# Eleven row slots in place of fifteen, and four more query weight pieces held for a layer

### Which function is being tuned?

```python
def peer_ffn(x, w_q, sub_keys, u_tab, v_tab):
    ...
    q = (xf @ w_q).reshape(t, PEER_HEADS, 2, PEER_DKEY // 2)
    scores = jnp.einsum('thpd,hpnd->thpn', q, sub_keys).astype(jnp.float32)
    s_top, i_top = lax.top_k(scores, PEER_TOPK)
    ...
    def block(args):
        x_blk, idx_blk, g_blk = args
        hid = jax.nn.gelu(jnp.einsum('td,thkd->thk', x_blk, u_tab[idx_blk]), approximate=False)
        coef = (g_blk * hid.astype(jnp.float32)).astype(x_blk.dtype)
        return jnp.einsum('thk,thkd->td', coef, v_tab[idx_blk])
    ...
def reference(...):
    for l in range(DEPTH):
        n = rms_norm(h, attn_norm[l])
        proj = n @ w_in[l]
        ...
        h = h + mixed @ w_out[l]
        h = h + peer_ffn(rms_norm(h, ffn_norm[l]), peer_wq[l], peer_keys[l], peer_u[l], peer_v[l])
    return h
```

### Which lines change?

The ring of gathered rows has 11 slots instead of 15, and the freed 16 KB per partition hold the four pieces 1, 3, 5 and 7 of the second half of `wq`. The last four held slots serve first as the buffer `keys_out` of the prologue, which lay in the ring; so they are kept out of the early loads of weights, and their first load waits until the prologue's copies out of that buffer have ended. `PLAN` is unchanged.

```diff
-SLOTS = 15
-HELD = (('wq', 0, 0), ('wq', 0, 2), ('wq', 0, 4), ('wq', 0, 6), ('wq', 1, 0), ('wq', 1, 2), ('wq', 1, 4), ('wq', 1, 6))
+SLOTS = 11
+HELD = (('wq', 0, 0), ('wq', 0, 2), ('wq', 0, 4), ('wq', 0, 6), ('wq', 1, 0), ('wq', 1, 2), ('wq', 1, 4), ('wq', 1, 6),
+        ('wq', 1, 1), ('wq', 1, 3), ('wq', 1, 5), ('wq', 1, 7))
+LATE = 4
...
         elif i < EARLY:
-            b = i % (WSLOTS + len(HELD))
+            b = i % (WSLOTS + len(HELD) - LATE)
...
-        bucket_of, bias_of, bias_wide, sketch, keys_out = ring[:, 8576:9600], ring[:, 9600:9604], ring[:, 9664:10176], ring[:, 10240:10896], ring[:, 11008:15104]
-        sT_first, xs_first, gates_w, gates_in = ring[:, 1408:2176], ring[:, 2176:2436], ring[:, 15104:15168], ring[:, 15168:15176]
+        bucket_of, bias_of, bias_wide, sketch, keys_out = ring[:, 8576:9600], ring[:, 9600:9604], ring[:, 9664:10176], ring[:, 10240:10896], held[:, (len(HELD) - LATE) * PIECE:len(HELD) * PIECE]
+        sT_first, xs_first, gates_w, gates_in = ring[:, 1408:2176], ring[:, 2176:2436], ring[:, 11008:11072], ring[:, 11072:11080]
...
                 b, last = LOADS[i]
+                if last is None and b >= WSLOTS + len(HELD) - LATE:
+                    sp.wait_ge(pro_scr, 16 * 7)
                 if last is not None:
                     sp.wait_ge(w_used, last + 1)
```

### What does the profiler show before the change?

The page is one execution under the profiler, slowest core; times in us unless marked ns, Lnnn a source line. Parts: engine busy times, 40 slices in busy tenths (PEclk is TensorE's granted clock), DMA queues, the critical chain, the costliest instruction groups (busy, mean ns, idle before and its releaser), DMA issues.

```text
span 3203.8 us, 29548 instructions
## 1 busy us (share of the span) xinstructions
PE 2018.5 (63%) x8998; PEld 931.6 (29%) x8998; DVE 2238.3 (70%) x5005; ACT 827.7 (26%) x2504; POOL 2009.3 (63%) x2085
## 2 busy tenths in 40 slices
PE   8884685977845574867663666696674567521424
PEld 4532431434312331334221332143331333100001
DVE  4489878687688868686568877766678866568240
ACT  3312313132323223113231231413322331310211
POOL 2035566657677766657557765756757776677675
PEclk9797787887977788888786777798785778765658
DMA  9389899999999999999999999999999999999998
GB/s 311 110 332 403 296 403 409 408 409 395 406 409 393 403 409 409 409 409 409 407 409 392 389 396 409 409 408 409 407 409 400 384 407 409 409 409 409 408 409 348
DMA packets 346892, 1247.17 MB, mean 389 GB/s; under 512 B 40578, under 2 KB 40648, under 8 KB 345456
## 3 DMA queue, kind: packets, MB, share of 16 engines
q0 software_dynamic: 295744, 1075.38, 84.9%
q1 hardware_dynamic: 48368, 158.69, 12.9%
q10 hardware_dynamic: 2624, 11.21, 0.9%
HBM read 1238.94 MB, written 6.20 MB: 389 GB/s over the span
## 4 chain that ended last, share of the span: by engine, by line
DMA 36%; DVE 20%; PE 17%; POOL 17%; issue 8%; ACT 2%; DVEq 0%; POOLq 0%; ACTq 0%
DMA ring<-in_peer_u,idxU 18%; POOL ring L511 17%; DMA ring<-in_peer_v,idxR 17%; DVE ring L1336 10%; PE accs L951 7%; PE work L968 4%; PE work L937 3%; DMA wring<-in_w_out 1%; DVE arena L1384 1%; PE work L1117 1%; PE work L928 1%; PE n2U L1247 0%; ACT arena L547 0%; DVE proj L1348 0%; DVE proj L1383 0%
## 5 line engine op out<-in xcount | busy, mean ns | idle before, releaser
L1336 DVE CUSTOM_DVE_ANT_0 ring<-ring,n2U 128x1024 f32<-128x1024 f32 x1024 | 1214.7, 1219 | 506.7 <-DMA ring<-in_peer_u,idxU 492.5
L511 POOL DMA_INDIRECT ring<-in_peer_u,idxU x1024 | 988.4, 965 | 683.1 <-issue 251.8
L511 POOL DMA_INDIRECT ring<-in_peer_v,idxR x1024 | 1004.7, 981 | 473.0 <-issue 255.0
L951 PE MATMUL accs<-ring,wv 128*32 128x512 f32 x4096 | 731.3, 850 | 782.6 <-DMA ring<-in_peer_v,idxR 758.6
L968 PE MATMUL work<-wring,nT 128*128 128x449 f32 (+1 forms) x1040 | 486.7, 598 | 55.1 <-DMA wring<-in_w_out 21.5
L951 PEld LDWEIGHTS accs<-ring,wv 128*32 128x32 f32 x4096 | 151.6, 137 | 1268.0 <-issue 1088.0
L575 ACT ACTIVATE wv<-stack,coefR 128x32 f32<-128x32 f32 x1024 | 238.0, 309 | 468.8 <-PE accs L951 451.5
L968 PEld LDWEIGHTS work<-wring,nT 128*128 128x128 f32 x1040 | 202.1, 200 | 309.0 <-issue 223.0
L547 ACT ACTIVATE arena<-work 128x512 f32<-128x512 f32 (+3 forms) x202 | 107.9, 564 | 411.3 <-PE work L937 193.5
L968 PE MATMUL work<-held,nT 128*128 128x512 f32 (+1 forms) x336 | 163.0, 615 | 6.7 <-issue 3.7
L968 PE MATMUL work<-wring,n2A 128*128 128x449 f32 x384 | 163.2, 547 | 0.0
(11 more groups left out here) (315 smaller groups left out, 2115.5 us busy)
## 6 DMA issues: line engine op xcount, KB each, us to landing
wring<-in_w_in SPq DMA_DIRECT2D x140, 449.0 KB, 6.7
wring<-in_peer_wq SPq DMA_DIRECT2D x64, 512.0 KB, 8.1
wring<-in_w_out SPq DMA_DIRECT2D x60, 512.0 KB, 7.4
ring<-in_peer_u,idxU POOLq DMA_INDIRECT x1024, 11.1
ring<-in_peer_v,idxR POOLq DMA_INDIRECT x1024, 11.2
held<-in_w_in SPq DMA_DIRECT2D x20, 449.0 KB, 7.5
held<-in_peer_wq SPq DMA_DIRECT2D x16, 512.0 KB, 9.2
arena<-keys_scr ACTq DMA_DIRECT2D x8, 1024.0 KB, 9.3
```

What stands on the lines that cost most here:

```text
L511: nc.gpsimd.indirect_dma_start(ring[:, s * D:(s + 1) * D], None, table, bass.IndirectOffsetOnAxis(ap=idx, axis=0)).then_inc(row_in[s], 16)
L951: ins = nc.tensor.matmul(acc[c][quarter(r), :], wv[:, d * QUARTER:(d + 1) * QUARTER], ring[:, s * D + 512 * c:s * D + 512 * c + 512], star ...
L1336: V.tensor_tensor_reduce(out=rw, in0=rw, in1=n2U[:], scale=1.0, scalar=0.0, op0=ALU.mult, op1=ALU.add, accum_out=hid[:, kk:kk + 1]).then_i ...
```

### How long did it take before?

| | before |
|---|---|
| median time | 3198.28 us |
| the profiled execution: time, span | 3205.86 us, 3203.8 us |
| busy share: TensorE, VectorE, ScalarE, GpSimd | 63%, 70%, 26%, 63% |
| bytes moved by DMA, mean rate | 1247.17 MB, 389 GB/s |
| share of 16 DMA engines: gathers (q0), SyncE's queue (q1) | 84.9%, 12.9% |
| the chain that ended last: DMA, VectorE, TensorE, GpSimd | 36%, 20%, 17%, 17% |

### What happened to the run time?

Slower: a run takes 2.1% more time than it did.

The changed kernel takes 3267.6 us, median of eight runs (3258.01 to 3275.03), against 3198.7 us for the kernel before, also eight runs. The ratio is 1.0213, with a 95% interval from 1.0194 to 1.0232: 69 us slower, just beyond the upper end of the predicted range.

The account below looks back on a forecast made before the run. The prediction took traffic of the 16 DMA engines, fed by GpSimd, at 409 GB/s as the bound. It summed 3198 - 31 (saved loads) + 44 (lost cover) = 3211 us, 8 times in 10 between 3165 and 3265.

Parts of the forecast that it names:

- the saved traffic is worth 31 us: Query-piece loads in three tiles of each layer: 24 fewer loads, 12.6 MB at 409 GB/s, save 30.8 us.
- the saving would not be enough: Whole kernel: 31 us saved against 44 us lost gives 3211 us, a little slower; chance of slower 0.46.
- both of its terms: Whole kernel: 31 us saved by fewer query-piece loads, and 44 us lost through less cover from the shorter ring.
- the lost cover costs 44 us: Ring of gathered rows: about 5 us lost per tile in selection and one in mixer, few smaller; 8 x 5.5 us.
- a lost backlog is not refilled, and so costs time, where no weights load: GpSimd's row issue: 1.29 us per row, no quicker than a 1.28 us transfer, so lost backlog stays lost there.
- each slot costs the same, 1.29 us of cover lost at each longer stretch: Ring: fifteen slots cover 19.3 us from issue to use, eleven 14.2; 5.2 us less cover lost at each longer stretch.
- The way to the other side: Ring: the 11 us backlog swallows nearly all lost cover, ten microseconds return as idle, 3177 us; chance of faster 0.36.

### Why the prediction had the direction and missed the size

The main cause, outright: four slots fewer in the ring of gathered rows take away the backlog of issued rows that bridged the stretches in which VectorE and TensorE do other work, and the DMA engines run below their rate far more often. With the slots alone taken away the kernel took 3293.17 us against 3197.32, +95.9 us at unchanged traffic. What the change buys with them, 24 weight loads of 512 KB, is worth 32.8 us. The rest, 63 us, is the measured 69 us within the noise.

- **That the saved traffic is worth 31 us: right.** 12.6 MB at 409 GB/s were put at 30.8 us. With the loads left out and all 15 slots kept the kernel fell by 32.8 us, to 3164.48 us. The engines were saturated where these loads stood, and GpSimd's issue of a row, put at 1.29 us and so no quicker than its transfer, did not eat up the gain.
- **That the saving would not be enough: right.** The forecast was slower, and both of its terms were there. Its margin was only 13 us, with a chance of 0.46, so the direction was no strong claim.
- **That the lost cover costs 44 us: this is the term that failed.** It measured 95.9 us, 12 us per tile. It failed in two steps. The first is in the sum itself: its words name a loss of about 5 us per tile in the selection and one in the mixer, and a few smaller ones, but 8 x 5.5 us counts little more than one of the two. By its words it would have been over 80 us, and 3198 - 31 + 80 = 3247 us. The second is where it looked, at the longer stretches of other work, one or two per tile. Between the traces before and after, the time that the DMA engines lost by running below 409 GB/s, counted in windows of 4 us, rose from 58 to 158 us: by 58 us in the mixer, 7 us per tile, by 17 us in the selection and by 25 us around the input, output and query projections. It came in more places and not in deeper ones: 179 windows in place of 57 ran below 390 GB/s, at a mean of 325 and 319 GB/s, and of the 158 us 121.5 us lie where GpSimd had no stop as long as 6 us within the 14 us before. With the measured term, 3198 - 31 + 96 = 3263 us, 5 us below the measured time.
- **That a lost backlog is not refilled, and so costs time, where no weights load: right in the main.** Of the 100 us added between the traces 25 us lie in the two stages in which most weights load, around the projections. The output projection of tile 2 shows how that can be: a group of four `V` rows waits there behind some 20 us of TensorE's product. With 15 slots GpSimd's stop of 13.14 us passed at about 409 GB/s; with 11 a stop of 16.12 us at the same place brought the rate down to 247. The weight loads that should have filled the gap hang on the same product, which frees their slots one by one: four of them were issued over 7.69 us.
- **That each slot costs the same, 1.29 us of cover lost at each longer stretch: wrong, and unsaid.** Thirteen slots cost 26.1 us and eleven 95.9. With 13 slots the added loss of 18 us in these windows lay in the mixer, and with 11 also in the selection and around the projections: shorter stretches begin to show that a longer ring bridged. GpSimd's wait for TensorE hardly moved at 13 slots (185.6 to 189.9 us) and reached 260.4 us at 11.
- **The way to the other side, that the landing time of 11 us was backlog that could be spared:** it was backlog, and with 11 slots it did shrink, to 7 us. But it was not to spare: at every depth that was run the kernel lost time as the backlog shrank, 26.1 us at 8.7 us to land and 95.9 us at 7.0.

How much of the 96 us each consumer causes was not taken apart by a run. The waits of GpSimd, +54 us on VectorE and +75 us on TensorE with the slots alone taken away, say that both take part; a wait of GpSimd is not a loss in itself, as the stop of 13.14 us at about 409 GB/s shows.

It is not the number of transfers in flight that eleven slots lack, as far as these rows tell. The quickest landing of a row was 4.1 us before and 4.3 us after, so by an estimate from these three to four rows of 1.28 us in flight keep the engines full, and from 3040 to 3200 us, where no mixer runs any more, the changed kernel did hold 405 GB/s. What it lacks is free slots. A slot is locked while its row waits to be used, and, since slots are reused in order, also after that while an earlier row waits: in the stall of tile 2 six of the eleven held rows that VectorE had used. A ring that is refilled out of order was not tried. The Trainium skill's page "DMA: Bandwidth & Descriptors" (section "Anatomy of one DMA — SWDGE (gpsimd) path") puts a DMA issued from GpSimd at 2.0 us and its bytes at 436 GB/s, an estimate of 3.2 us for a lone row of 512 KB; no run here shows a lone row, and the quickest of these, at 4.1 us, had other traffic beside it.

### What carries over to other kernels?

Before trading buffers of a saturated stream for less traffic, price both on the same scale: bytes divided by the rate the stream holds, against the time the stream would lose while its consumers do something else. Read the second neither from the median landing time nor from the longest waits for a free buffer: here places with a wait of 10 us or more within the 14 us before made up 7 of the 158 us lost with the changed kernel. Read it from short windows of the transfer rate, added up over every stage, and check that the sum counts every place that the reasoning names.

The surest price is a run with fewer buffers and nothing else changed. Here two slots of fifteen cost 26 us and the next two 70 us. Two slots would have held two of the four pieces, worth about 16 us by half of the 32.8 us measured for all four (an estimate), so the smaller trade would have lost too.

### What was not expected of the hardware?

A GpSimd queue that stands still for 13 us with hardly any loss of DMA rate is less of a warning than it looks. One of 16 us at the same place, with four rows fewer issued beyond the waiting group, brings the rate to 247 GB/s: the wait of the issuing engine alone does not say whether the transfers suffer. And the landing time fell with the depth of the ring (11.1, 8.7 and 7.0 us at 15, 13 and 11 slots) while the kernel became slower: a shorter time to land was here the sign of a queue running empty.
